# The last square of each norm added on VectorE, one ones-product for the sum, and a table load ahead of the root's wait

**Profiler page.** How to read it: one execution, slowest core, us unless ns; L and a number is a source line. 1 busy time by engine, 2 the same in 40 slices (tenths; PEclk the granted TensorE clock), 3 DMA queues, 4 the chain that set the end, 5 groups by cost and what they waited for, 6 DMA issues and landing times. The chain is left out here.

```text
span 2348.2 us, 34636 instructions
## 1 busy us (share of the span) xinstructions
PE 2317.2 (99%) x11106; PEld 1760.8 (75%) x11106; DVE 1076.2 (46%) x2160; ACT 618.2 (26%) x1351; POOL 1571.4 (67%) x818
## 2 busy tenths in 40 slices
PE   7999999999999999999999999999999999999997
PEld 5666688878888876666788788888787667888886
DVE  5677653464314346776534543153545854110112
ACT  4334710231101233347202311012321863000001
POOL 5564377777777775643677777777765437777775
PEclk9999999999999999999999999999999999999999
DMA  6223022322323222230233223232372102232322
GB/s 202 71 80 103 16 80 91 99 89 91 97 91 96 92 91 72 72 108 20 72 91 98 90 91 97 91 98 90 130 224 88 37 20 90 90 98 90 99 89 90
DMA packets 61586, 212.65 MB, mean 91 GB/s; under 512 B 6344, under 2 KB 6728, under 8 KB 61328
## 3 DMA queue, kind: packets, MB, share of 16 engines
q1 hardware_dynamic: 54368, 194.38, 26.5%
q10 hardware_dynamic: 7088, 16.58, 2.1%
HBM read 208.78 MB, written 10.01 MB: 93 GB/s over the span
## 5 line engine op out<-in xcount | busy, mean ns | idle before, releaser
L512 PE MATMUL out_tile<-arena_r,w_hi 128*128 128x512 f32 x5240 | 1647.6, 395 | 0.0
L512 PEld LDWEIGHTS out_tile<-arena_r,w_hi 128*128 128x128 f32 x5240 | 984.9, 188 | 237.6 <-issue 1.9
L512 PE MATMUL out_tile<-arena_r,w_lo 128*128 128x512 f32 x2620 | 1045.1, 399 | 5.3 <-POOL w_lo L1941 3.6
L1935 POOL TENSOR_TENSOR w_hi<-weight_ring,cst 128x1024 fp32r<-128x1024 f32 (+1 forms) x348 | 656.2, 1886 | 539.8 <-PE out_tile L512 476.8
L1941 POOL TENSOR_TENSOR w_lo<-weight_ring,w_hi 128x1024 fp32r<-128x1024 f32 (+1 forms) x348 | 836.2, 2403 | 26.9
L512 PEld LDWEIGHTS out_tile<-arena_r,w_lo 128*128 128x128 f32 x2620 | 492.4, 188 | 149.4 <-issue 22.6
L1457 DVE TENSOR_TENSOR x<-out_tile,x 128x512 f32<-128x512 f32 x72 | 49.8, 692 | 360.3 <-PE out_tile L512 360.3
L1275 ACT ACTIVATE work<-out_tile,p 128x512 f32<-128x512 f32 x88 | 65.9, 774 | 412.0 <-PE out_tile L512 412.0
L1721 DVE SCALAR_TENSOR_TENSOR work<-out_tile,p,work 128x511 f32<-128x511 f32 x88 | 65.6, 745 | 224.5 <-ACT work L1275 224.5
L1960 POOL TENSOR_SCALAR work<-work,small 128x128 f32<-128x128 f32 (+2 forms) x60 | 34.9, 581 | 114.8 <-DVE small L1511 100.1
L1148 ACT ACTIVATE arena<-turned 128x128 f32<-128x128 f32 (+1 forms) x224 | 84.9, 430 | 46.6 <-PE turned L658 45.6
(11 more groups left out here) (223 smaller groups left out, 1913.1 us busy)
## 6 DMA issues: line engine op xcount, KB each, us to landing
weight_ring<-stream SPq DMA_DIRECT2D x356, 512.0 KB, 3.5
arena<-bias_rows ACTq DMA_DIRECT2D x4, 2048.0 KB, 11.9
bias_rows<-bias_kept ACTq DMA_DIRECT2D x2, 2556.0 KB, 23.7
bias_rows<-bias_kept SPq DMA_DIRECT2D x1, 2556.0 KB, 15.6
x<-x_t SPq DMA_DIRECT2D x4, 512.0 KB, 9.0
arena<-w ACTq DMA_DIRECT2D x1, 2048.0 KB, 9.0
out_t<-arena SPq DMA_DIRECT2D x8, 256.0 KB, 2.2
cst<-consts SPq DMA_DIRECT2D x1, 576.0 KB, 13.9
```

Of the source, the lines that this page charges most:

```text
L512: ins = pe.matmul(out, l, r, start=start and n == 0, stop=stop and n == 2, **kw)
L1935: pool.tensor_tensor(blocks_of(w_hi[:, s % SPLIT, :], used), blocks_of(ring[:, s, :], used), cols(cst, C_ONE).unsqueeze(1).to_broadcast([P ...
```

**Starting point.**

| what | value |
|---|---|
| median of 3 runs | 2352.7 us (2352.55 to 2354.78) |
| span of the profiled execution | 2348.2 us |
| PE busy | 2317.2 us (99%) |
| POOL busy | 1571.4 us (67%) |
| DVE busy | 1076.2 us (46%) |
| ACT busy | 618.2 us (26%) |
| granted TensorE clock, every slice of 40 | 9 tenths or more |

**Computes.**

```python
def rms_norm(x, g):
    xf = x.astype(jnp.float32)
    y = xf * lax.rsqrt(jnp.mean(xf * xf, axis=-1, keepdims=True) + EPS)
    return (y * g.astype(jnp.float32)).astype(x.dtype)

    for l in range(DEPTH):                      # first block, DEPTH = 2
        h = rms_norm(x, norm_mix[l])
        z = h @ w_in[l]
        ...
        x = x + merged @ w_out[l]
        h = rms_norm(x, norm_ffn[l])
        u = causal_dwconv(h @ w_up[l], conv_w[l], conv_b[l])
        val, gat = u[..., :D_FF], u[..., D_FF:]
        x = x + (jax.nn.silu(gat) * val) @ w_down[l]
```

**Modification.** With one exception, VectorE now adds all eight squares (seven adds, the last into `newton`), and `norm_sum` is one product that waits for the seventh add. The exception is the closing norm, after the last residual (`last=True`, `final=True`): it keeps six adds and two products. In `root`, a one-column activation with the root's function stands ahead of the wait for the sum, at all seven norms. The counts that waits go by move from DC - 2 to DC - 1 adds per norm.

```diff
     def wait_added(self, eng, L, which, k):
-        eng.wait_ge(self.square_added, L * 2 * (DC - 2) + (which * (DC - 2) + k))
+        eng.wait_ge(self.square_added, L * 2 * (DC - 1) + (which * (DC - 1) + k))
...
-                def norm_sum(L, which):
-
-                    norms.wait_added(pe, L, which, DC - 2)
+                def norm_sum(L, which, last=False):
+
+                    norms.wait_added(pe, L, which, DC - 2 if last else DC - 1)
                     plain(pe)
-                    pe.matmul(stat[which % 2][:, :], ones, newton[:, :], start=True, stop=False)
-                    norms.wait_square(pe, L, which, DC - 1)
-                    plain(pe)
-                    pe.matmul(stat[which % 2][:, :], ones, sq[:, (DC - 1) % 3, :], start=False, stop=True)\
-                      .then_inc(norms.square_used, 1)
+                    ins = pe.matmul(stat[which % 2][:, :], ones, newton[:, :], start=True, stop=not last)
+                    if last:
+                        norms.wait_square(pe, L, which, DC - 1)
+                        plain(pe)
+                        ins = pe.matmul(stat[which % 2][:, :], ones, sq[:, (DC - 1) % 3, :], start=False, stop=True)
+                    ins.then_inc(norms.square_used, 1)
...
-            norm_sum(LAYERS + 1, MIX)
+            norm_sum(LAYERS + 1, MIX, last=True)
...
             def root(L, which):
 
+                load_table(ACT.Abs_reciprocal_sqrt)
                 norms.wait_summed(act, L, which)
...
-            def add_square(L, which, k, total=None):
-
-                if k < 1 or k == DC - 1:
+            def add_square(L, which, k, total=None, final=False):
+
+                newest = DC - 2 if final else DC - 1
+                if k < 1 or k > newest:
                     return
                 norms.wait_square(dve, L, which, k)
                 total = stat[1 - which][:, :] if total is None else total
-                dve.tensor_tensor(newton[:, :] if k == DC - 2 else total, sq[:, 0, :] if k == 1 else total,
+                dve.tensor_tensor(newton[:, :] if k == newest else total, sq[:, 0, :] if k == 1 else total,
                                   sq[:, k % 3, :], ALU.add).then_inc(norms.square_added, 1)
                 dve.drain()
...
                     if early:
-                        add_square(norm[0], norm[1], j - 1)
+                        add_square(norm[0], norm[1], j - 1, final=True)
...
                     if norm and j >= 1 and not early:
-                        add_square(norm[0], norm[1], j - 1)
+                        add_square(norm[0], norm[1], j - 1, final=not raw)
```

**Predicted.** TensorE, busy 99% of the span, was taken as the bound. Five norms after a residual (+1.75 us), the first norm (-0.85 to 0) and the end (+0.15) summed to about +1.3 us: 2354.0 us, range 2351.4 to 2356.4.

**Effect.** The edit hardly moved the run time (+0.24%).

The changed kernel took 2358.38 us (median of 10 runs, 2355.34 to 2359.19), the kernel before 2352.38 us (10 runs, 2350.43 to 2354.78). The ratio is 1.0024, with a 95% interval from 1.0016 to 1.0032: slower by 6.0 us, outside the predicted range of 2351.4 to 2356.4 us.

The account below looks back on a forecast made before the run.

Parts of the forecast that it names:

- between -0.85 and 0: First norm: its squares are long ready, so removing one ones-product changes the time by -0.85 to 0 us.
- The term of the five norms after a residual: At each, 0.85 us of TensorE work is traded for 1.2 us of waiting: 5 x 0.35 = +1.75 us.
- Slack of about 2 us: After a residual, the root moves 0.35 us later, but about 2 us remain before the normalised input is wanted.
- The table load: In the root: loading early gains nothing, as the load already starts ahead of the wait for the sum.
- 0.15 forecast: Closing norm: the table arrives last there, so the dummy activation adds 0.15 us.
- The strongest way to be slower: Later root also stalls the pass over the normalised input: about 1 us per norm, 2358.5 us; slower by over 0.2%: 0.06.

**Why the prediction was wrong.**

**The main cause of the slowdown is the first norm, where GpSimd holds VectorE's seventh add.** Both inputs of the add lie in SBUF, and it meets a part of the weight split that GpSimd has just begun: it takes 2.21 us where other adds take 0.69. What stands behind it in VectorE's queue and then in ScalarE's queue moves back, so that the first root comes at 26.97 instead of 24.77 us. GpSimd then holds a cast of VectorE for 1.1 us more. TensorE, which has one product less to do and had no pause there before, stands still for 3.47 us at the normalised input, and then runs 3 us at half clock, which costs 1.5 us more. The start costs 3.45 us between the two profiles, in a kernel that measured 6.0 us slower (2358.38 against 2352.38). This was tried with only the running total of these squares moved to PSUM: three adds beside such a split took 2.28 us in all, the pause fell to 0.86 us, no half clock followed it, and the kernel took 2354.41 us, 4.0 us less. That edit also frees an add of 2.67 us that was held before the change as well, so how the 4.0 us divide is not measured. An estimate from the rows: of the 2.2 us by which the root is late, 1.5 are the hold (2.21 less 0.69) and the other 0.7 the add itself. With only the further add put into the kernel before, the trace shows the hold (2.10 us) and a start 2.06 us longer, while the median rose by no more than 0.4 us (2352.75).

**The step that failed: the first norm "between -0.85 and 0".** The prediction held that its squares are long ready, which is true of the wait on TensorE (its one product ran at 21.07 without waiting), and looked no further. It gave the add no place in VectorE's queue and no price by its operands. The queue mattered, since the raw input's lower parts, ScalarE's upper parts and the root itself stand behind the add. And the price was to be read: in the trace of before, the adds from `newton` and `sq`, both SBUF, were up to 2.66 us long, those from PSUM and `sq` never over 0.69 us (the three numbers are the shortest, the median and the longest, in ns):

```profile
L1439 DVE TENSOR_TENSOR stat<-stat,sq x24: 690/690/690, 451.7 to 2327.8; 128x512 f32<-128x512 f32 x24
...
L1439 DVE TENSOR_TENSOR newton<-newton,sq x5: 691/693/2662, 9.8 to 17.4; 128x512 f32<-128x512 f32 x5
```

In the place of "between -0.85 and 0" the runs showed +3.45 us.

Here the Trainium skill, SBUF — State Buffer, section "Who interferes with whom", bears on the case: it says that a VectorE instruction with two SBUF inputs contends with a GpSimd instruction that reads SBUF, and that one with at most one SBUF input does not, unless it runs in a mode that uses both ports, which a cast can. Whoever comes first keeps the shared ports for its whole instruction, and the other is blocked. By that rule, the traces agree: the adds with two SBUF inputs took 2.21 and 2.10 us, started 0.31 and 0.43 us behind GpSimd, the adds with a PSUM input 0.69 us each at the same time, and casts from SBUF to SBUF were held as well (1.37 and 2.14 us). That these casts ran in such a mode no row shows.

**The term of the five norms after a residual was right.** 5 x 0.35 = 1.75 us were forecast; the shift is 0.42, 0.45, 0.39, 0.41 and 0.30 us, 1.97 in all. The mechanism was the one named: TensorE's 0.85 us of work became a delay of about 1.2 us for the longer chain square, lower part, add. The kernel with the total in PSUM keeps these five terms, 1.95 us in its trace. Its median stays 2.0 us above the one before, but that nearness is luck: its trace has 3.9 us, since the start and the attention of the second block lose there too.

**"Slack of about 2 us" before the normalised input is wanted was wrong for the FFN norms,** though nothing hung on it while the sum and the root moved together. In the kernel before, at the second layer's FFN norm, VectorE finishes a lower part at 1317.25 us and TensorE takes it at 1317.32: no slack is left there. With the product of ones placed one chunk later, TensorE no longer waited for the add and met the normalised input 1.1 us too early at both FFN norms of the first block. There the product that was removed cannot be earned by TensorE alone: the chain of root, Newton step and normalisation has to get shorter too. At the second block's first norm the same edit did earn it, 0.84 us.

**The table load was judged rightly.** Before the change, its 1.28 us were already ahead of the wait for the sum; with the further activation alone the kernel took 2352.44 us against 2352.39 of before. The Trainium skill, ScalarE: Activation LUTs, section "What ACT_TABLE_LOAD costs", gives about 1283 ns for the load, and the rows have 1.28 us; a further drain of about 1380 ns, which it adds for every switch, is not in the rows (before the change the closing norm's load ends at 2336.89 us and its root starts at 2336.90). The closing norm cost 0.11 us (0.15 forecast).

**The strongest way to be slower had the right size, and its mechanism acts, but at another place.** It named a late root that stalls the pass over the normalised input, at about 1 us per norm and 2358.5 us. That the size was met is luck: no such stall came at the five norms. It came at the first one, with 3.47 us. With the total in PSUM the pause there is 0.86 us, and TensorE then follows VectorE through the whole pair at 1.53 us per chunk instead of its own 1.40, which makes 0.7 us more. Its chance of 0.06 was too low.

What stays open: the two profiles differ by 7.8 us and the medians by 6.0. By the spans alone the medians are 2350.6 us (31 executions of before) and 2355.75: 5.2 us, and the other 0.8 us lie outside the span and are not explained. One half-clock stretch of 1.54 us near 950 us is in the changed kernel's profile and not in that of before; the kernel with only the table load shows one like it in the first layer. Whether the change makes it more frequent wasn't tried. The 0.73 us at the end of the second block's attention are in all three kernels with the seventh adds at every norm. There TensorE waits for GpSimd's half of a scaling, 0.91 us instead of 0.19, since VectorE begins its half first. A kernel with one further add at the first norm alone has 0.24 us of it. Why the order turns isn't shown.

**What to carry to other kernels.**

Before work is moved to VectorE, look at three things beside the wait that it ends: what stands behind it in that queue, whether both its inputs lie in SBUF, and whether GpSimd is busy at that moment; a running total in PSUM kept the add at 0.69 us here. Price one-time stages (the first norm, the prologue) by rows of their own, as they have neighbours that the steady stages don't. And a product taken off the bounding engine earns its time only if what that engine takes next is ready earlier as well: follow the chain past the sum to the next operand.

**What the runs showed of the hardware.**

- A VectorE add of 128x512 with both inputs in SBUF, started 0.31 us into a GpSimd tensor operation of 1.98 us, ended 0.54 us after it: 2.21 us instead of 0.69. With one input in PSUM three adds took 2.28 us beside such an operation.
- A cast from SBUF to SBUF started 0.04 us behind GpSimd took 2.14 us instead of 0.42, and one of 128x128, started 1.11 us behind, 1.37 us instead of 0.23. By the rows, less work on TensorE brought this about: its weight slot came back earlier, so GpSimd's split began at 26.13 instead of 26.81 us.
- Of two halves of one scaling on VectorE and GpSimd, GpSimd's took 0.69 us when it began first and 0.94 us when VectorE did.
- TensorE took a chunk of three-part products every 1.40 us, and every 1.53 us once it had to wait for VectorE's two operations per chunk.
- A pause of 3.47 us on TensorE was followed by 3 us at a granted clock of 0.50, and a pause of 0.86 us by none. Such a stretch cost about 1.5 us. Without a pause it came twice, each time behind sixteen products of 32x32, and the same place ran without it in other profiles.
